# A PEER decoder block on eight cores: expert gathers in two rounds, up products in column groups, closing norm on 128 partitions

### What does this kernel compute?

```python
def peer_ffn(xn, wq, keys, down, up):
    q = (xn @ wq).reshape(B, T, 8, 2, 128)
    s = jnp.einsum("bthpd,hpnd->bthpn", q, keys)
    ...                                      # top 16 of each half, top 16 of the sums
    gate = jax.nn.softmax(top_score, axis=-1)
    u = jnp.take(down, expert_idx, axis=0)
    hidden = jnp.einsum("rd,rhkd->rhk", xn, u)
    act = gate * jax.nn.gelu(hidden, approximate=False)
    v = jnp.take(up, expert_idx, axis=0)
    return jnp.einsum("rhk,rhkd->rd", act, v)
...
h = h + peer_ffn(rms_norm(h, ffn_norm_g), peer_wq, peer_keys, peer_down, peer_up)
h = rms_norm(h, final_norm_g)
```

### Which lines change?

The order of the gathers becomes all 32 down tiles, then all 32 up tiles, and only the last up tile is gathered in quarters. `spread` has a buffer for each tile, and VectorE makes the weights of tile i-1 after the dot of tile i. The four products of an up tile go to one PSUM bank on four groups of 32 partitions. The closing norm works on 128 partitions by 512 columns: one square with its sum, a product with `fold_rep` that adds the four partial sums of each position, then two halves of 256 columns, each with a store of its own. The host puts the output's rows back in order.

```diff
 BLOCK_HEADS = HEADS // BLOCKS
 TILES = BLOCKS * TOPK
 EARLY_TILES = 2
-QUARTERED = 2
+QUARTERED = 1
 V_MIX, V_PS, V_DW, V_DB, V_LG, V_LB, V_PB, V_FFN = 0, 16, 24, 272, 280, 288, 296, 304
...
 B_SCORE = (0, 1)
 B_UP = 4
 B_FINAL = 0
-GATHERS = [(0, 0)] + [x for i in range(1, TILES) for x in ((0, i), (1, i - 1))] + [(1, TILES - 1)]
+B_SUM = 5
+GATHERS = [(0, i) for i in range(TILES)] + [(1, i) for i in range(TILES)]
 def down_load(i):
...
     index_4, _ = place("index_4", [P, QUARTERED, 4], U32)
     hidden, _ = place("hidden", [P, TILES])
     gelu, _ = place("gelu", [P, TILES])
-    spread, _ = place("spread", [P, 2, OWN])
+    spread, _ = place("spread", [P, TILES, OWN])
     fg = at("fg", [1, D], F32, o_grep)
-    fg_rep = at("fg_rep", [OWN, D], F32, o_y_out)
-    out_sb = at("out_sb", [OWN, D], F32, o_mid)
-    assert o_pool - o_mid >= 4 * D
-    junk2 = at("junk2", [OWN, D], F32, o_xrep)
+    fg_rep = at("fg_rep", [P, COLS], F32, o_y_out)
+    out_sb = at("out_sb", [P, COLS], F32, o_mid)
+    junk2 = at("junk2", [P, COLS], F32, o_xrep)
     rstd1, rstd3, ssq3 = small[:, 0:1], small[:, 1:2], small[:, 4:8]
     exp_sum, exp_rec, part_id = small[:, 8:9], small[:, 9:10], small[:, 10:11]
-    rstd4, ssq4 = small[0:OWN, 2:3], small[0:OWN, 12:16]
+    rstd4, ssq4 = small[:, 2:3], small[:, 12:13]
     std_ln, _ = place("std_ln", [P, OWN])
     ctx = ExitStack()
...
         sp.wait_ge(xrep_step, 1)
         sp.dma_start(fg[:], fg_d).then_inc(s_fg, 16)
-        for ready, cols in ((final_act, slice(0, D // 2)), (final, slice(D // 2, D))):
-            sp.wait_ge(ready, 2)
+        for ready, cols in ((final_act, slice(0, COLS // 2)), (final, slice(COLS // 2, COLS))):
+            sp.wait_ge(ready, 1)
             sp.dma_start(out_d[:, cols], out_sb[:, cols]).then_inc(s_out, 16)
         sp.wait_ge(s_out, 16 * 2)
...
             if i == EARLY_TILES:
                 exponentials(1)
             if i == 3 * EARLY_TILES:
-                for b in range(4):
-                    act.wait_ge(fg_ready, b + 1)
-                    nc.scalar.activation(fg_rep[:, b * COLS:(b + 1) * COLS], ps[0:OWN, B_FINAL + b, :],
-                                         ACT.Copy).then_inc(fg_kept, 1)
+                act.wait_ge(fg_ready, 4)
+                nc.scalar.activation(fg_rep[:], ps[:, B_FINAL, :], ACT.Copy).then_inc(fg_kept, 1)
             act.wait_ge(hidden_ready, i + 1)
             nc.scalar.activation(gelu[:, i:i + 1], hidden[:, i:i + 1], ACT.Gelu).then_inc(gelu_ready, 1)
         nc.scalar.activation(small[:, 17:18], ones[:, 0:1], ACT.Sqrt)
-        for b in range(4):
-            act.wait_ge(quarter_done, b + 1)
-            nc.scalar.activation(junk2[:, b * COLS:(b + 1) * COLS], ps[0:OWN, B_UP + b, :], ACT.Square,
-                                 accum_out=ssq4[:, b:b + 1]).then_inc(sq4, 1)
+        act.wait_ge(quarter_done, 4)
+        nc.scalar.activation(junk2[:], ps[:, B_UP, :], ACT.Square, accum_out=ssq4).then_inc(sq4, 1)
         act.wait_ge(var4, 1)
         nc.scalar.activation(rstd4, rstd4, ACT.Sqrt).then_inc(std4, 1)
         act.wait_ge(rs4, 1)
-        act.wait_ge(gained, 3)
-        for b in (0, 1):
-            part = out_sb[:, b * COLS:(b + 1) * COLS]
-            nc.scalar.activation(part, part, ACT.Copy, scale=rstd4).then_inc(final_act, 1)
+        act.wait_ge(gained, 1)
+        part = out_sb[:, 0:COLS // 2]
+        nc.scalar.activation(part, part, ACT.Copy, scale=rstd4).then_inc(final_act, 1)
     @block.tensor
...
         pe.wait_ge(h1_sq, 4)
         for b in range(4):
-            matmul(ps[0:OWN, B_UP + b, :], ident[:, 0:OWN], h1[:, b * COLS:(b + 1) * COLS], start=True, stop=False)
+            matmul(ps[b * OWN:(b + 1) * OWN, B_UP, :], ident[:, 0:OWN], h1[:, b * COLS:(b + 1) * COLS], start=True, stop=False)
+        pe.wait_ge(index_ready, BLOCKS)
+        pe.wait_ge(s_fg, 16)
+        for b in range(4):
+            matmul(ps[b * OWN:(b + 1) * OWN, B_FINAL, :], ones[0:1, 0:OWN], fg[:, b * COLS:(b + 1) * COLS], start=True,
+                   stop=True).then_inc(fg_ready, 1)
         for i in range(TILES):
-            if i == 2 * EARLY_TILES:
-                pe.wait_ge(index_ready, BLOCKS)
-                pe.wait_ge(s_fg, 16)
-                for b in range(4):
-                    matmul(ps[0:OWN, B_FINAL + b, :], ones[0:1, 0:OWN], fg[:, b * COLS:(b + 1) * COLS], start=True,
-                           stop=True).then_inc(fg_ready, 1)
             quartered = i - (TILES - QUARTERED)
             pe.wait_ge(spread_ready, i + 1)
             if quartered < 0:
...
             for b in range(4):
                 if quartered >= 0:
                     pe.wait_ge(s_quarter[quartered][b], 16)
-                m = matmul(ps[0:OWN, B_UP + b, :], spread[:, i % 2, :],
+                m = matmul(ps[b * OWN:(b + 1) * OWN, B_UP, :], spread[:, i, :],
                            ring[up_load(i) % RING][:, b * COLS:(b + 1) * COLS], start=False, stop=(i == TILES - 1))
                 if i == TILES - 1:
                     m.then_inc(quarter_done, 1)
             if i < TILES - 1:
                 m.then_inc(up_used, 1)
+        pe.wait_ge(sq4, 1)
+        matmul(ps[:, B_SUM, 0:1], fold_rep[:].rearrange("p a t -> p (a t)"), ssq4, start=True,
+               stop=True).then_inc(sum4, 1)
     @block.vector
...
             rows = ring[down_load(i) % RING][:, :]
             v_.scalar_tensor_tensor(out=rows, in0=rows, scalar=1.0, in1=xrep[:], op0=ALU.mult, op1=ALU.mult,
                                     accum_out=hidden[:, i:i + 1]).then_inc(hidden_ready, 1)
+        def weigh(i):
             dve.wait_ge(gelu_ready, i + 1)
-            if i >= 2:
-                dve.wait_ge(up_used, i - 1)
-            v_.tensor_scalar(spread[:, i % 2, :], fold32[:], gelu[:, i:i + 1], gate[:, i:i + 1], ALU.mult,
+            v_.tensor_scalar(spread[:, i, :], fold32[:], gelu[:, i:i + 1], gate[:, i:i + 1], ALU.mult,
                              ALU.mult).then_inc(spread_ready, 1)
         for i in range(EARLY_TILES):
             dot(i)
+        for i in range(EARLY_TILES):
+            weigh(i)
         route(1)
         ranked_before(0)
         for i in range(EARLY_TILES, TILES):
             dot(i)
-        def gain(b):
-            dve.wait_ge(sq4, b + 1)
-            cols = slice(b * COLS, (b + 1) * COLS)
-            v_.tensor_tensor(out_sb[:, cols], ps[0:OWN, B_UP + b, :], fg_rep[:, cols], ALU.mult).then_inc(gained, 1)
-        dve.wait_ge(fg_kept, 4)
-        for b in range(3):
-            gain(b)
-        dve.wait_ge(sq4, 4)
-        v_.tensor_reduce(rstd4, ssq4, AX.X, ALU.add).then_inc(sum4, 1)
+            if i > EARLY_TILES:
+                weigh(i - 1)
+        weigh(TILES - 1)
+        dve.wait_ge(fg_kept, 1)
+        dve.wait_ge(sq4, 1)
+        half = slice(0, COLS // 2)
+        v_.tensor_tensor(out_sb[:, half], ps[:, B_UP, half], fg_rep[:, half], ALU.mult).then_inc(gained, 1)
         dve.wait_ge(sum4, 1)
-        v_.tensor_scalar(rstd4, rstd4, 1.0 / D, RMS_EPS, ALU.mult, ALU.add).then_inc(var4, 1)
+        v_.tensor_scalar(rstd4, ps[:, B_SUM, 0:1], 1.0 / D, RMS_EPS, ALU.mult, ALU.add).then_inc(var4, 1)
         dve.wait_ge(std4, 1)
         v_.reciprocal(rstd4, rstd4).then_inc(rs4, 1)
         dve.wait_ge(rs4, 1)
-        cols = slice(3 * COLS, 4 * COLS)
-        v_.scalar_tensor_tensor(out=out_sb[:, cols], in0=ps[0:OWN, B_UP + 3, :], scalar=rstd4, in1=fg_rep[:, cols],
+        half = slice(COLS // 2, COLS)
+        v_.scalar_tensor_tensor(out=out_sb[:, half], in0=ps[:, B_UP, half], scalar=rstd4, in1=fg_rep[:, half],
                                 op0=ALU.mult, op1=ALU.mult).then_inc(final, 1)
-        dve.wait_ge(gained, 3)
-        part = out_sb[:, 2 * COLS:3 * COLS]
-        v_.tensor_scalar(part, part, rstd4, None, ALU.mult).then_inc(final, 1)
     ctx.close()
...
         maps.append({f"in_{k}": arrays[k] for k in order})
     nc = bass.Bass("TRN2", target_bir_lowering=False)
     aps = [nc.dram_tensor(k, v.shape, mybir.dt.from_np(v.dtype), kind="ExternalInput").ap() for k, v in maps[0].items()]
-    out = nc.dram_tensor("out", (OWN, D), F32, kind="ExternalOutput").ap()
+    out = nc.dram_tensor("out", (P, COLS), F32, kind="ExternalOutput").ap()
     bass_hymba_peer_block(nc, *aps, out)
     r = run_bass_kernel_spmd(nc, maps, core_ids=list(range(CORES)))
-    return np.concatenate([r.results[core]["out"] for core in range(CORES)])[None]
+    out = [r.results[core]["out"].reshape(4, OWN, COLS).transpose(1, 0, 2).reshape(OWN, D) for core in range(CORES)]
+    return np.concatenate(out)[None]
```

### What did one profiled run look like?

How to read it: one execution, slowest core, us unless ns; L and a number is a source line. 1 busy time by engine, 2 the same in 40 slices (tenths; PEclk the granted TensorE clock), 3 DMA queues, 4 the chain that set the end, 5 groups by cost and what they waited for, 6 DMA issues and landing times.

```text
span 411.3 us, 3236 instructions; the slowest of 8 cores (406.6 to 411.3 us)
## 1 busy us (share of the span) xinstructions
PE 286.2 (70%) x1010; PEld 85.3 (21%) x1010; DVE 138.4 (34%) x228; ACT 49.0 (12%) x111; POOL 99.8 (24%) x95
## 2 busy tenths in 40 slices
PE   0997655788678775685538579995855866668683
PEld 0332212245123111050014111221111111111110
DVE  4100905500000013016014863665345254353353
ACT  2022000101410122011002112000000000000014
POOL 0000000013000000001770075687254234570000
PEclk9999999998755678556556966999899889898898
DMA  7999999999999999999999999999999999999961
GB/s 226 323 341 343 337 338 343 336 343 327 339 343 339 325 342 339 333 342 342 338 339 344 325 327 347 340 340 347 327 343 337 324 330 347 339 347 348 321 226 28
DMA packets 18899, 133.28 MB, mean 324 GB/s; under 512 B 2178, under 2 KB 2306, under 8 KB 3010
## 3 DMA queue, kind: packets, MB, share of 16 engines
q0 software_dynamic: 9568, 67.11, 48.0%
q1 hardware_dynamic: 9316, 65.98, 47.8%
HBM read 132.83 MB, written 0.26 MB: 324 GB/s over the span
## 4 chain that ended last, share of the span: by engine, by line
DMA 48%; SPq 31%; PE 12%; issue 4%; DVE 3%; ACT 1%; ACTq 0%; DVEq 0%; POOL 0%; POOLq 0%
SPq L258 30%; DMA ring<-in_up,index 30%; DMA ring<-in_weights 18%; PE ps L656 9%; DVE ring L858 1%; PE ps L647 1%; PE ps L474 1%; PE ps L548 1%; SPq L264 1%; ACT L439 1%; ACT out_sb L453 0%; DVE match L832 0%; DVE match L829 0%; DVE chosen L834 0%; ACT junk L445 0%
## 5 line engine op out<-in xcount | busy, mean ns | idle before, releaser
L656 PE MATMUL ps<-ring,spread 128*32 128x512 f32 x256 | 128.4, 655 | 47.1 <-DMA ring<-in_up,index 40.5
L858 DVE SCALAR_TENSOR_TENSOR ring<-ring,xrep 128x2048 f32<-128x2048 f32 x32 | 73.3, 2291 | 73.8 <-DMA ring<-in_down,index 73.7
L474 PE MATMUL ps<-ring,hg 128*64 128x512 f32 x192 | 48.5, 628 | 30.1 <-DMA ring<-in_weights 30.0
L321 POOL DMA_INDIRECT ring<-in_down,index x32 | 33.7, 1053 | 119.5 <-DVE index L837 95.5
L321 POOL DMA_INDIRECT ring<-in_up,index x30 | 47.1, 1570 | 53.5 <-PE ps L656 43.4
L656 PEld LDWEIGHTS ps<-ring,spread 128*32 128x32 f32 x256 | 28.6, 119 | 147.6 <-issue 147.3
L474 PE MATMUL ps<-ring,xg 128*32 128x512 f32 x128 | 28.7, 969 | 22.8 <-DMA ring<-in_weights 22.8
L474 PE MATMUL ps<-ring,mix 128*32 128x512 f32 x128 | 25.7, 886 | 8.8 <-DMA ring<-in_weights 8.8
L474 PEld LDWEIGHTS ps<-ring,hg 128*64 128x64 f32 x192 | 13.9, 142 | 58.2 <-issue 58.0
L439 ACT ACTIVATE gelu<-hidden 128x1 f32<-128x1 f32 x32 | 6.5, 202 | 153.2 <-DVE ring L858 153.2
L863 DVE TENSOR_SCALAR spread<-fold,gelu,gate 128x32 f32<-128x32 f32 x32 | 10.1, 315 | 40.7 <-ACT gelu L439 24.8
(11 more groups left out here) (128 smaller groups left out, 164.2 us busy)
## 6 DMA issues: line engine op xcount, KB each, us to landing
ring<-in_weights SPq DMA_DIRECT2D x60, 1024.0 KB, 34.0
pool_w<-in_pool_w SPq DMA_DIRECT2D x1, 1024.0 KB, 33.6
keys<-in_keys SPq DMA_DIRECT2D x1, 1024.0 KB, 34.4
ring<-in_up,index POOLq DMA_INDIRECT x38, 39.2
hT<-in_hT SPq DMA_DIRECT2D x1, 512.0 KB, 4.1
ring<-in_down,index POOLq DMA_INDIRECT x32, 40.8
out<-out_sb SPq DMA_DIRECT2D x2, 128.0 KB, 2.1
vec<-in_vec SPq DMA_DIRECT2D x1, 160.0 KB, 4.2
```

Source lines behind the costliest of these rows:

```text
L321: nc.gpsimd.indirect_dma_start(rows[:, :], None, up_d if is_up else down_d, bass.IndirectOffsetOnAxis(ap=index[:, i:i + 1], axis=0)).then_ ...
L474: m = matmul(ps[part:part + width, bank, :], stationary[:, k0 + k, :], ring[c % RING][:, k * COLS:(k + 1) * COLS], start=(r == 0 and k * w ...
L656: m = matmul(ps[0:OWN, B_UP + b, :], spread[:, i % 2, :], ring[up_load(i) % RING][:, b * COLS:(b + 1) * COLS], start=False, stop=(i == TIL ...
L858: v_.scalar_tensor_tensor(out=rows, in0=rows, scalar=1.0, in1=xrep[:], op0=ALU.mult, op1=ALU.mult, accum_out=hidden[:, i:i + 1]).then_inc( ...
```

### How fast was the old version?

| | before |
|---|---|
| time, median of 3 runs | 412.52 us (411.57 to 412.69) |
| the profiled execution's own time | 413.6 us |
| its span, slowest core | 411.3 us (the others 406.6 to 409.9) |
| HBM traffic over the span | 324 GB/s |
| TensorE busy | 286.2 us (70%) |
| VectorE busy | 138.4 us (34%) |
| GpSimd busy | 99.8 us (24%) |
| ScalarE busy | 49.0 us (12%) |
| chain that ended last | DMA 48%, SyncE's queue 31%, TensorE 12% |

### What happened to the run time?

Faster: a run takes 0.53% less time than it did.

The changed kernel takes 410.34 us (median of 10 runs, 409.11 to 411.47) against 412.54 us of the kernel before in the same runs: a ratio of 0.9947, 95% interval 0.9929 to 0.9964, so 2.2 us less with an interval of 1.5 to 2.9 us. The profiled execution took 409.8 us with a span of 407.9 us.

A forecast was written before the change was run, and what follows sets the result against it. It took DMA to bound the kernel where the change acts, leaving only the tail to win: 5 us if the last load lands near 398 us, 2.5 if near 401, taken as 3.7, giving 408.8 us, range 406.0 to 412.0.

The forecast's parts named there:

- DMA bounds the stretch: From 320 to 360 us: sixteen queues always busy at 334 GB/s; same 64 MB moved, so nothing won until loads end.
- A tile's products cost 1.8 us instead of 4.0: Up round: four column groups cut a tile to about 1.8 us of TensorE, less than its 3.1 us of DMA.
- Only one tile comes last: Kernel's tail: last down tile long done, weights ready, one up tile last, where TensorE worked 7.0 us on two before.
- 3.7 us in the sum: Whole kernel: gain taken between 5 us and 2.5 us, depending on when the last load lands.
- either case of the sum: End of products: last load near 398 us, products near 400, 5 us won; or near 401, products near 402.3, 2.5 won.
- The closing norm stays near 3.3 us: After the products: one square, one more product for the sum, shorter scalings, near 3.3 us; store the same size.
- The queues might run dry in the down round: Down tiles alone: VectorE frees slots late, gathers issue late, queues dry some 6 us, 415 us; slower by over 0.3%: 0.12.

### Why was the prediction right in its direction and too large in its sum?

The kernel fell from 412.54 to 410.34 us; 408.8 us had been predicted, 3.7 us less than before. The main cause of the measured 2.2 us is that less is left to do once the last gather has landed: the up products run in four column groups at a time, so that they end 2.25 us behind the last landing instead of 3.04 us, and norm and store on 128 partitions take 5.4 us instead of 6.2 us. The two rounds (all down tiles, then all up tiles) bring nothing that can be measured. The kernel before with the new norm and its stores alone (and padded stationaries, which keep the products serial) took 0.9985 of its time (interval 0.9968 to 1.0001), 0.6 us less; with norm and column groups it took 0.9931 (0.9909 to 0.9953). So the groups bring 0.54%, 2.2 us, of the 2.8 us, with an interval of about 1.1 to 3.4 us by those of the two ratios; the whole change, with the rounds, takes 0.9947 (0.9929 to 0.9964).

- *DMA bounds the stretch, and nothing is won until the loads end.* Right. The DMA share is 0.98 to 1.01 in all windows of the changed kernel from 200 to 390 us and 0.99 to 1.00 in those of the kernel before from 240 to 380 us, each on its slowest core, and the last gather packet ends at 399.4 us before and 399.2 us after, as means of eight cores.
- *A tile's products cost 1.8 us instead of 4.0 and fit into the 3.1 us of its DMA.* Right: 62.5/32 = 1.95 us, and TensorE's whole idle time in front of them, 112.5 us, ends with landings. The number hid a second effect: at full clock such a tile takes 1.00 us, and the prediction said nothing of the clock, which fell to 0.50. The products of the query matrix, from which it scaled the cost, run at a low clock too: 1061 ns each in the median, in windows with a granted clock of 0.50 to 0.74 (150 to 200 us of the kernel before). The Trainium skill ("TensorE: Matmul & The Clock Gate", Part 3) says that narrow products placed in distinct column groups run concurrently; this trace agrees, with 256 instructions in 62.5 us of busy time at 1057 ns each, so 4.3 at a time.
- *Only one tile comes last, and the end of the products moves forward by 2.5 to 5 us, 3.7 us in the sum.* This is the step that failed, by its size: by the traces, the end of the products moved towards the last landing by 0.8 us. The 7.0 us of products that end the kernel before were not all behind the last landing: they started 3.9 us ahead of it on the slowest core, whose last gather ended at 401.89 us, later than either case of the sum assumed, so that 3.1 us lay behind it (3.04 us as the mean of the cores) and not 4 to 7. After the change 2.25 us lie behind it, not 1.3 to 2: the last tile but one, tile 30, isn't gathered in quarters any more, so its products start only when all of it is there, about 2.0 us ahead of the last landing, and at half clock they take 1.9 us in front of the last tile. What the shape allows was seen in two runs. With TensorE kept busy by extra products the granted clock was 1.00 at the end and the products ended 1.5 us behind the last landing; with the order of before, each tile's weights made at once and the last two tiles in quarters they ended 1.6 us behind it. There TensorE had begun on the last two tiles 3.9 us ahead of the landing, and the clock rose from 0.50 to 1.00 while it worked on them, to 0.90 as the mean from the last landing to the end of the products. In the changed kernel that mean is 0.56: on the three cores where the clock stayed at 0.50 throughout, the products ended 2.4 to 2.5 us behind the landing, on the one where it rose first (mean 0.71) 1.8 us. The run with the extra products keeps the late start on tile 30 and changes the clock, so the low clock is worth 0.7 us of the 2.25 us. What an earlier start would bring by itself stays open: in the run that had it the clock rose too, and quarters for the last two tiles were never tried in two rounds.
- *The closing norm stays near 3.3 us and the store is the same.* Wrong, to the other side: from the last product to the first store 3.37 us became 2.89 us, from there to the end 2.86 us became 2.55 us. That 0.8 us was missing in the sum and made up for a part of the other error, so it is in part luck that the total came as near as it did: the products by themselves give 0.8 us of the 3.7 us that were forecast for them. ScalarE's two scalings in a row, 1.33 us, became one of 0.51 us; the added product for the sum takes 0.35 us (0.57 us where the clock is 0.50). The new shape isn't optional with column groups: with squares, gains and stores on 32 partitions at a time the kernel took 414.73 us, 3.3 us more than the changed one by the ratios to the kernel before. ScalarE's four squares took 3.2 us in a row instead of one in 0.7 us once all four products ended together, and the store took 0.7 us longer. The Trainium skill ("TensorEngine Tiling (Array Packing)", PSUM Bottleneck) warns that after a fourfold speedup of TensorE the copy out of PSUM may become the bottleneck; that run agrees, where the squares that read PSUM take 3.2 us behind the last product.
- *The queues might run dry in the down round, 415 us.* That didn't happen. VectorE was busy for the whole of 240 to 280 us and GpSimd for 17.8 us in each 20, and the DMA share stayed at 0.98 or more until 390 us.

That the rounds are neutral was seen by putting the order back alone in the changed kernel: 0.9942 (0.9922 to 0.9962) of the time before, against 0.9947. In the kernel before, the products of 4.0 us a tile were short enough beside the 6.2 us that a down and an up tile take to load, and the last down tile's dot and weights were done at 400.3 us, while tile 30's products ran. The rounds alone, with serial products, took 426.84 us in the one run made of them: 3.53 us a tile against 3.1 us of DMA.

What stays open: the norm's share of 0.6 us has an interval that reaches zero. In the trace of the kernel with the new norm alone, the norm is 0.5 us shorter on every core, but the span is 408.7 us as before: the last gather landed 0.6 us later, and the store with its end took 2.91 us although its packets took no longer than in the changed kernel, for a reason not found. Of the 2.3 us by which the column groups then shorten the span (408.7 to 406.4 us), the products account for 1.3 us; an earlier last landing (0.6 us) and a shorter store (0.4 us) are the rest, and whether the groups cause those wasn't shown. The gain from the higher clock (0.7 us in the trace) isn't resolved in the times.

### What carries over to other kernels?

At the end of a kernel that DMA bounds, ask what lies behind the last landing, core by core, and not how long the last uninterrupted stretch of an engine is: only the part behind the landing can be won. When products are made concurrent, everything that was hidden behind their sequence (squares, copies out of PSUM) must be widened with them. A run that is to isolate one part must also put back the order of the small operations that feed it, since here a weight made one step late put the end of the products 2.5 us later.

### What did the runs show of the hardware that was not expected?

- TensorE's clock was lower with the better packing. From 320 to 360 us it was busy 27.11 us of 40 at a granted clock of 0.88 before, and 25.12 us of 40 at 0.50 after, with four products at a time in bursts of 1.9 us: a nearly equal busy share stood beside both. Twenty-eight extra products in the last 50 us brought it to 0.96 from 360 to 380 us and to 1.00 afterwards. The Trainium skill ("TensorE: Matmul & The Clock Gate", Part 1) says that "the default state is throttled, and activity releases the throttle"; the run with the extra products agrees, where the clock went from 0.50 to 1.00 between 361 and 362 us, after the extra products had left TensorE without idle time.
- A tile of eight concurrent instructions took 1.00 us at full clock, where eight serial ones take 7.04/2 = 3.5 us in the kernel before: 3.5 times less.
- GpSimd's issue of a gather can take up to three times as long while VectorE works. In the traces of the kernels before and after, on all cores, the 562 issues during which VectorE was idle took 0.94 us in the median and at most 1.17 us; the others took from 0.93 to 3.05 us. What decides how long those take stays open. In the changed kernel, in the down round and then in the up round (start, us):

```profile
246.56 2.15 POOL L321 DMA_INDIRECT ring<-in_down,index  x1 [0.27 <-issue]
...
339.32 0.94 POOL L321 DMA_INDIRECT ring<-in_up,index  x1 [2.26 <-PE ps L649]
```

  At 2.42 us from one issue to the next it is still faster than the 3.1 us of a tile's DMA, but not by much.
- The sixteen DMA engines don't end together: with a share of 0.53 from 396 to 398 us and 0.10 from 398 to 400 us, the last gather ended at 400.13 us on the slowest core, and between 397.2 and 400.3 us on the eight.
